# Softmax sinks written by TensorE instead of VectorE, and exponentials ahead of the PSUM copies on ScalarE

**Profiler page.** How to read it: one execution, slowest core, us unless ns; L and a number is a source line. 1 busy time by engine, 2 the same in 40 slices (tenths; PEclk the granted TensorE clock), 3 DMA queues, 4 the chain that set the end, 5 groups by cost and what they waited for, 6 DMA issues and landing times.

```text
span 3153.0 us, 49105 instructions
## 1 busy us (share of the span) xinstructions
PE 3022.5 (96%) x20814; PEld 2417.6 (77%) x20814; DVE 1030.0 (33%) x1482; ACT 945.4 (30%) x1080; POOL 1262.4 (40%) x443
## 2 busy tenths in 40 slices
PE   8999999999999967899999999998999999999998
PEld 6768778887888854769998788886888867678886
DVE  4441242223211147324444421126211145441213
ACT  3243322223222227432332322223222235432222
POOL 4354334443434341323331444444434346534433
PEclk9999999999999988999999999999999999999999
DMA  4202222222222222341111222222222221112222
GB/s 180 90 30 92 92 87 97 95 96 80 93 94 94 93 80 94 120 145 40 44 44 40 81 93 93 94 93 81 93 94 93 93 84 41 67 67 94 93 94 80
DMA packets 42572, 271.82 MB, mean 86 GB/s; under 512 B 4737, under 2 KB 4865, under 8 KB 12705
## 3 DMA queue, kind: packets, MB, share of 16 engines
q1 hardware_dynamic: 39312, 252.64, 22.6%
q10 hardware_dynamic: 3088, 16.65, 1.3%
HBM read 254.59 MB, written 14.68 MB: 85 GB/s over the span
## 4 chain that ended last, share of the span: by engine, by line
issue 58%; PE 22%; POOL 17%; DVE 3%; DVEq 0%; POOLq 0%; ACT 0%
POOL w_lo L487 15%; PE ps L793 8%; PE ps L619 3%; PE ps L620 3%; PE ps L621 3%; POOL ybuf L560 1%; PE ps L706 1%; PE ps L746 1%; PE ps L683 1%; POOL x_res L587 1%; DVE work L1442 0%; PE ps L778 0%; PE ps L765 0%; PE ps L713 0%; DVE work L1525 0%
## 5 line engine op out<-in xcount | busy, mean ns | idle before, releaser
L487 POOL TENSOR_TENSOR w_lo<-w_raw,w_hi 128x2048 fp32r<-128x2048 f32 x220 | 1023.9, 4655 | 1557.5 <-ACT w_hi L1034 1548.6
L619 PE MATMUL ps<-act_hi,w_hi 128*128 128x512 f32 x2240 | 894.8, 399 | 42.3 <-DVE act_lo L1470 23.3
L620 PE MATMUL ps<-act_lo,w_hi 128*128 128x512 f32 x2240 | 888.7, 397 | 0.0
L621 PE MATMUL ps<-act_hi,w_lo 128*128 128x512 f32 x2240 | 888.2, 397 | 0.0
L1034 ACT CAST w_hi<-w_raw 128x2048 fp32r<-128x2048 f32 x219 | 417.4, 1906 | 1040.9 <-PE ps L621 1016.6
L619 PEld LDWEIGHTS ps<-act_hi,w_hi 128*128 128x128 f32 x2240 | 424.3, 189 | 155.8 <-issue 26.3
L621 PEld LDWEIGHTS ps<-act_hi,w_lo 128*128 128x128 f32 x2240 | 424.3, 189 | 100.9
L620 PEld LDWEIGHTS ps<-act_lo,w_hi 128*128 128x128 f32 x2240 | 424.6, 190 | 100.5 <-issue 1.7
L619 PE MATMUL ps<-hid_hi,w_hi 128*128 128x512 f32 x1184 | 470.5, 397 | 10.7 <-POOL w_lo L487 8.4
L621 PE MATMUL ps<-hid_hi,w_lo 128*128 128x512 f32 x1184 | 467.8, 395 | 0.0
L620 PE MATMUL ps<-hid_lo,w_hi 128*128 128x512 f32 x1120 | 442.8, 395 | 0.0
(11 more groups left out here) (252 smaller groups left out, 2400.7 us busy)
## 6 DMA issues: line engine op xcount, KB each, us to landing
w_raw<-stream SPq DMA_DIRECT2D x224, 1024.0 KB, 4.8
spill<-work ACTq DMA_DIRECT2D x5, 2048.0 KB, 7.0
scratch<-spill SPq DMA_DIRECT2D x24, 256.0 KB, 3.8
work<-bias_in SPq DMA_DIRECT2D x1, 3072.0 KB, 18.9
work<-spill SPq DMA_DIRECT2D x12, 256.0 KB, 3.2
x_res<-x_in SPq DMA_DIRECT2D x2, 1024.0 KB, 8.1
spill<-area ACTq DMA_DIRECT2D x4, 512.0 KB, 3.4
area<-spill SPq DMA_DIRECT2D x7, 256.0 KB, 2.8
```

The source lines that it names most:

```text
L487: tt(w_lo[:, s, :], w_raw[:, s, :], w_hi[:, s, :].bitcast(F32), ALU.subtract).then_inc(S["lo_made"], 1)
L619: mm(out, wh, hi[:, k, :], start=(k == 0) if begin is None else begin, stop=False)
L620: mm(out, wh, lo[:, k, :], start=False, stop=False)
L621: return mm(out, wl, hi[:, k, :], start=False, stop=end)
```

**Timings so far.**

| | before |
|---|---|
| median of 3 runs | 3155.41 us |
| the profiled execution, its time | 3154.85 us |
| its span in the profile | 3153.0 us |
| mean granted clock of TensorE | 0.979 |
| TensorE matmul (PE) busy | 3022.5 us (96%) |
| GpSimd (POOL) busy | 1262.4 us (40%) |
| VectorE (DVE) busy | 1030.0 us (33%) |
| ScalarE (ACT) busy | 945.4 us (30%) |
| window 171 to 210 us (holds the first attention): PE, POOL, ACT, DVE busy | 37.12, 32.22, 29.42, 22.42 us of 39 |
| window 2630 to 2700 us (holds the second attention): PE, POOL, ACT, DVE busy | 65.77, 57.88, 53.43, 46.81 us of 70 |

**Reference program.**

```python
def neighbourhood_attention(q, k, v, rpb):
    ...
    s = jnp.einsum('brjqhd,brjkhd->bhrjqk', qb, kb).astype(jnp.float32) * (dh ** -0.5)
    ...
    s = jnp.where(jnp.asarray(mask), s + bias[None], NEG_INF)
    p = jax.nn.softmax(s, axis=-1).astype(v.dtype)
    o = jnp.einsum('bhrjqk,brjkhd->brjqhd', p, vb)
    return o.reshape(B, S, H * dh)

def swa_sinks(xq, k_sh, v_sh, w_q, b_q, w_o, b_o, sinks):
    ...
    s = jnp.einsum('bnqkgd,bnskd->bnkgqs', q, kb).astype(jnp.float32) * (ATT_HEAD ** -0.5)
    ...
    s = jnp.where(valid[None, :, None, None], s, MASK_VALUE)
    sink = jnp.broadcast_to(
        sinks.astype(jnp.float32).reshape(1, 1, KV_HEADS, GROUP, 1, 1), s.shape[:-1] + (1,))
    p = jax.nn.softmax(jnp.concatenate([s, sink], axis=-1), axis=-1)[..., :-1]
    o = jnp.einsum('bnkgqs,bnskd->bnqkgd', p.astype(vb.dtype), vb)
    o = o.reshape(B, T, Q_HEADS * ATT_HEAD)
    return o @ w_o + b_o
```

**Change tried.** In the second attention TensorE writes the sink column itself, by one matmul of the identity with one column of `sinks` per head, ahead of the scores in the steps with t % 4 < 2; VectorE's copies, their drains and the semaphore `at_sink` go. In both attentions ScalarE takes the exponentials of step t ahead of the two copies of step t-3.

```diff
@@ TensorE, attention @@
                         if t >= 2:
                             pe.wait_ge(S["at_added"], g0 + t - 1)
-                        elif a == 1:
-                            pe.wait_ge(S["at_sink"], t + 1)
                         for h in range(2):
                             out = ps[:, SCORE_BANKS[t % 2] + h, :]
+                            if a == 1 and t % 4 < 2:
+                                mm(out[:, 256:257], c("ident"), sinks[:, 2 * (t // 4) + h:2 * (t // 4) + h + 1], start=True, stop=True)
                             for part, keys in enumerate(k_of(t, h)):
@@ ScalarE, attention @@
                 for t in range(steps + 3):
+                    if t < steps:
+                        act.wait_ge(S["at_max"], g0 + t + 1)
+                        if t >= 2:
+                            act.wait_ge(S["at_recip"], g0 + t - 1)
+                        for h in range(2):
+                            p = p_buf[:, t % 4, h, 0:KEYS[a]]
+                            inst = af(p, p, ACT.Exp, bias=tiny(NEG_MAX, t)[:, h:h + 1], accum_out=tiny(SUM, t)[:, h:h + 1])
+                        inst.then_inc(S["at_exp"], 1)
                     if a == 0 and 3 <= t <= steps + 2:
                         u = t - 3
                         act.wait_ge(S["at_vt"], u + 1)
...
                         nc.scalar.copy(pt_buf[:, u % 2, :, :, :],
                                        ps[:, TURN_BANKS[u % 2], :].rearrange("p (h a k) -> p h a k", h=2, a=2)).then_inc(S["at_ptsb"], 1)
-                    if t < steps:
-                        act.wait_ge(S["at_max"], g0 + t + 1)
-                        if t >= 2:
-                            act.wait_ge(S["at_recip"], g0 + t - 1)
-                        for h in range(2):
-                            p = p_buf[:, t % 4, h, 0:KEYS[a]]
-                            inst = af(p, p, ACT.Exp, bias=tiny(NEG_MAX, t)[:, h:h + 1], accum_out=tiny(SUM, t)[:, h:h + 1])
-                        inst.then_inc(S["at_exp"], 1)
@@ VectorE, attention @@
                 g0, steps = 16 * a, STEPS[a]
-                def sinks_of(t):
-                    b = SCORE_BANKS[t % 2]
-                    return copy(ps[:, b:b + 2, 256:257], sinks[:, 2 * (t // 4):2 * (t // 4) + 2].unsqueeze(2))
-
-                if a == 1:
-                    for t in range(2):
-                        sinks_of(t).then_inc(S["at_sink"], 1)
                 for t in range(steps + 4):
...
-                        if a == 1 and t + 2 < steps and (t + 2) % 4 < 2:
-                            dve.drain()
-                            inst = sinks_of(t + 2)
                         inst.then_inc(S["at_added"], 1)
```

More of the change, by code:

```diff
@@ L203, in build @@
             "qk_sq", "qk_sum", "qk_mean", "qk_root", "qk_recip", "qk_bcast", "qk_done",
-            "at_s", "at_added", "at_max", "at_exp", "at_recip", "at_p", "at_pt", "at_ptsb", "at_vblk", "at_vt", "at_vtok", "at_o", "at_osb", "at_sink", "vtok_mm", "vtok_out",
+            "at_s", "at_added", "at_max", "at_exp", "at_recip", "at_p", "at_pt", "at_ptsb", "at_vblk", "at_vt", "at_vtok", "at_o", "at_osb", "vtok_mm", "vtok_out",
             "t_made", "mix_made", "mix_hi", "mix_lo", "lora_mm", "lora_lo", "lora_out", "lora_g_out", "spilled",
```

**Predicted.** The prediction took a loop through ScalarE, with sinks added, to set the second attention's pace at 2.18 us a step. It summed 9.6 us there, 3.2 in the first and an even start to 13 us: 3168.5 us, range 3160 to 3178.

**After the run.** Run time went up by 0.73%.

| | before | after |
|---|---|---|
| median, 9 runs each | 3161.2 us (3152.02 to 3170.25) | 3182.11 us (3175.07 to 3191.67) |
| ratio to before | | 1.0073, interval 1.0056 to 1.0088 |
| span in the profile | 3153.0 us | 3186.3 us |
| PE, POOL, DVE, ACT busy | 3022.5, 1262.4, 1030.0, 945.4 us | 3050.5, 1263.1, 1028.3, 942.1 us |
| first attention, first scores to the first matmul of the attention branch | 42.5 us | 45.2 us |

The kernel is slower by 0.73%, some 23 us (18 to 28). In the profiles the two attentions account for it, and for somewhat more than the middle of that interval: 2.7 us more in the first, 26.1 in the second, less 0.9 us because TensorE starts the second one sooner (it waits 1.19 us for it instead of 2.13), together 27.9 us. The spans differ by more, 33.3 us.

The account below looks back on a forecast made before the run.

Parts of the forecast that it names:

- the price of a sink: Second attention, TensorE: two one-column matmuls in 16 of 32 steps, 0.21 us per matmul, 0.42 per step, 6.7 us in all.
- the forecast's pace: Second attention: 2.18 us a step instead of 1.85, with 0.42 us for the sinks in each second turn.
- loop through ScalarE: Second attention: scores, exponentials, copy, product with V, scores two steps on; 4.15 us for two steps against 3.7.
- The sum: Both attentions: 9.6 us in the second, 3.2 us in the first, the start even; 13 us in all.
- 0.3 us won and as much lost: Start of second attention: 0.3 us won by not waiting for VectorE's sinks, as much lost to the first two sink matmuls.
- 3.2 us more: First attention: copy of V's turn behind the exponentials, about 2.4 us a step instead of 2.14, over 12 steps.
- 9.6 us: Second attention: 2.18 us a step instead of 1.85, over some 29 steps.
- The other side named in the prediction: Second attention: earlier exponentials feed GpSimd sooner in the filling, its pace hides sink matmuls; 3154 us, no separate chance given.

**Why the prediction was wrong.**

**The main cause.** The kernel became 0.73% slower, about 23 us, because TensorE was given work that it had no room for. It already needed 1.83 us of the 1.85 us that a step of the second attention took, and each of the 16 steps (of 32) that set the sinks now took it 1.25 us more. There a one-column matmul on all 128 rows of the array stood ahead of each head's scores, and the scores of the two heads, which use 64 rows each, no longer ran side by side. With the sinks on TensorE as the only change, the kernel took 1.0061 times as long and the second attention 91.0 us instead of 68.7.

**Direction.** The forecast, 3168.5 us or 13 us more, was slower, as it came; but its range ended at 3178 us and the median was 3182.11 us, and the likeliest outcome, within 0.5% (0.60), did not come. Of the 13.6 us above the forecast, 5.8 are its starting value: 3155.41 us was the median of 3 runs, and that of 9 is 3161.2. The rest is the change itself, which by the ratio cost 23 us and not 13.

**The step that failed: the price of a sink, 0.42 us per step, 6.7 us in all.** It was read from one-column matmuls that stand in a row (16 instructions in 1.68 us), and only some 3 us of it entered the forecast's pace, as a supplement to a loop through ScalarE. Measured, a step with sinks took 1.25 us more, 20 us over the 16 steps. For the matmuls themselves the price is near: two of them together took 0.53 us when both stood ahead of the scores, and 0.31 us each where the change puts them. What it left out is the neighbours. Both heads' scores took 0.66 us together, running side by side. With a matmul on all 128 rows ahead of each head's scores, the heads run one after the other, 0.64 us for each: with the two sinks 1.91 in all. So half of the 1.25 us, 0.62, is overlap lost between the heads, which the forecast had at nothing. Two other kernels show that it is this. With the same matmuls, both sinks first, the group took 1.19 us, and the second attention 79.0 us instead of 94.9. With the sinks left between the scores, but each made by a matmul over the 64 rows of its own head, the group took 1.11 us, and the second attention 78.0 us.

**Pages that bear on it.** The Trainium skill says in "TensorE: Matmul & The Clock Gate", Part 3 on packing small matmuls, that a weight load overlaps running matmuls only when their row groups differ. The times of the scores fit that: eight instructions of two heads take as long as the four of one head alone, 0.66 against 0.64 us. The word "only" does not hold in this trace: while the weight slabs are multiplied, on all 128 rows, a matmul of 0.40 us starts every 0.23 us, and with it starts the next one's load of 0.19 us. The Trainium skill's page "TensorEngine Tiling (Array Packing)", Key Properties, adds that a change of tiling mode drains the engine; no run here has that price by itself.

**The clock in the filling, a missing term.** The sum had 0.3 us won and as much lost at the start of the second attention. Measured, TensorE's wait ahead of it was 0.9 us shorter, but the filling of the pipeline, from the first sink or score matmul to step 5, took 17.1 us instead of 10.7, with 10.2 us at the lower clock level (1.2 GHz, granted 0.50) instead of 3.4. TensorE was busy all through those 10.2 us. By an estimate, some 3.6 of the 6.4 us more are the sinks' own work in steps 0, 1 and 4 (in steps 0 and 4 sinks and scores took 1.87 and 1.80 us where scores alone take 0.66), which leaves about 2.8 us for the clock. Both profiles of the changed kernel and that of the sinks on TensorE alone show the long stretch; with both sinks ahead of the scores, or each on its head's half of the rows, there was none, and the filling took 10.3 to 10.5 us. What brings it about stays open: the profiles that have it also share the moment at which the stage starts behind the clock's last change.

**The loop through ScalarE: right in size.** The exponentials ahead of the copy were to make two steps take 4.15 us (the forecast's own terms, 1.86, 1.0, 0.59 and 0.6, add up to 4.05), and the order alone did: 2.09 us a step and 7.1 us more in the second attention, as VectorE kept the sinks. In the first attention 3.2 us more were forecast and 2.7 measured; its terms, 3.2 and 1.50 us for two steps against 2.14 a step over 12 steps, give 2.5, so the rounding up to 2.4 us a step and not the reasoning made the 3.2. But the forecast made this loop the bound of the whole, with the sinks as a supplement. In truth TensorE's own work was the bound in steps with sinks, and the loop only in those without. So the order added only 3.9 us to the second attention on top of the sinks (91.0 to 94.9), and the two parts overlap.

**The sum again.** For the second attention 9.6 us were forecast. Measured are 6.4 us in the filling and 2.60 less 1.85 us over some 26 steps, 19.5 us, together 25.9; the stage shows 26.1.

**The other side named in the prediction**, sinks hidden in GpSimd's pace and no change, needed slack on TensorE. There was almost none: it needed 1.83 us a step where GpSimd needed 1.85.

**What to carry to other kernels.**

Before a small matmul is put among others, look at which rows its neighbours use: one on the whole array between two on half the array costs more than itself, as it ends their running side by side. Price it from a place with the same neighbours, and group the whole-array ones ahead of the others. When work goes from an engine with time to spare to one that is within about 1% of the bound, nearly all of it is paid for: here the sinks on TensorE alone added 22.3 us to the stage. Taking it off the engine with time to spare gave back 0.9 us, once, at the start.

**What the runs showed of the hardware.**

- Four score instructions of one head hold TensorE as long (0.64 us) as eight of two heads on different halves of the rows (0.66 us), at the full clock.
- Matmuls on different halves of the rows did not start in program order: with each sink on its head's 64 rows, the second head's sink started 0.01 us after the first score instruction of the first head, though three more stood ahead of it in the program. The Trainium skill's page "TensorE: Matmul & The Clock Gate", Part 3, says that matmuls start and end strictly in program order; here the measurement decides, for starts as the profile records them.
- The stretch at the lower clock level (granted 0.50) at the start of the second attention was 10.2 us long, with TensorE busy all through, in three of three profiles that had a whole-array one-column matmul ahead of each head's scores. There was none in two of two with both ahead of all scores, nor in the one with each on half the rows. Whether the placing or the moment at which the stage starts makes the difference, no run shows.
